# A gate pair made in the other layer's front, and value gathers that may land in idle u rows of the ring

## What was changed

Vectors 4 and 5 of layer 1 are computed one by one in layer 0's front, between the first attention units of the context, and no longer in layer 1's front; their broadcast moves to step 120 of layer 0's gathers. The last 16 v gathers of each layer may also take the eight u rows of the ring, and rows last used by a v gather count as eight places newer. Weight blocks that go into such u rows then wait for all sums, the first block of `KV1` waits for four sums fewer, and the output projection waits for each half of the turned attention by itself.

```diff
--- before.py
+++ after.py
@@ -169,9 +169,10 @@
     s += [("in", 0, 0, ctx), ("adaT", 0, 4, 2), ("adaD", 0, 4, 2), ("ada", 0, 6, 2)]
     s += [("poolA", CTX, 0), ("poolA", CTX, 1), ("tqk", 0, 2, "k"), ("tqk", 0, 3, "k"), ("poolA", CTX, 2), ("poolA", CTX, 3)]
     s += [("in", 0, 1, (2,)), ("rope", 0, 2, "q", 0), ("rope", 0, 2, "q", 1), ("in", 0, 1, (3,)), ("adaT", 0, 6, 2), ("adaD", 0, 6, 2)]
-    s += [("poolB", CTX, 0), ("poolB", CTX, 1), ("poolB", CTX, 2), ("poolB", CTX, 3), ("tqk", 0, 2, "q")]
-    s += att_close(0, CTX, 0, 6 * len(first), {0: [("rope", 0, 3, "q", 0)], 1: [("rope", 0, 3, "q", 1), ("ada", 0, 8, 2)], 2: [("tqk", 0, 3, "q")],
-                                               3: [("adaT", 0, 8, 2)], 4: [("adaD", 0, 8, 2)], 5: [("bc", 0, CTX, G1), ("ada", 1, 0, 2)],
+    s += [("poolB", CTX, 0), ("poolB", CTX, 1), ("poolB", CTX, 2), ("poolB", CTX, 3), ("tqk", 0, 2, "q"), ("ada", 1, 4, 1)]
+    s += att_close(0, CTX, 0, 6 * len(first), {0: [("rope", 0, 3, "q", 0), ("ada", 1, 5, 1), ("adaT", 1, 4, 1)],
+                                               1: [("rope", 0, 3, "q", 1), ("adaD", 1, 4, 1)],
+                                               2: [("tqk", 0, 3, "q"), ("adaT", 1, 5, 1), ("ada", 0, 8, 2)], 3: [("adaD", 1, 5, 1), ("adaT", 0, 8, 2)], 4: [("adaD", 0, 8, 2)], 5: [("bc", 0, CTX, G1), ("ada", 1, 0, 2)],
                                                7: [("adaT", 1, 0, 2)], 8: [("adaD", 1, 0, 2)]})
     s += [("out", 0, first, 0), ("outD", 0, first, 0), ("out", 0, first, 1), ("ada", 0, 10, 2), ("outD", 0, first, 1), *[("normA", 0, 2, t) for t in first],
           *[("normB", 0, 2, t) for t in first], ("adaT", 0, 10, 2), ("ada", 1, 2, 1), ("adaD", 0, 10, 2),
@@ -265,6 +266,7 @@
     put(f, 111, ("rope", 1, 0, "qk", 2))
     put(f, 113, ("tqk", 1, 0, "q"), ("tqk", 1, 0, "k"))
     att_wide(f, 1, PART, 114, 0, 8)
+    put(f, 120, ("bc", 1, LAT, G1))
     put(f, 127, ("mask", 1))
     return f
 
@@ -274,9 +276,8 @@
     first = (0,) if ALONE[1] else lat
     s = [("normA", 1, 1, 1), ("mask", 0), ("normB", 1, 1, 1), ("hT", 1, 1, second),
          ("in", 1, 2, second), ("rope", 1, 1, "k", 1), ("rope", 1, 1, "k", 2), ("tqk", 1, 1, "k")]
-    s += [("restA", 0), ("restM", 0), ("restE", 0), ("restA", 1), ("restM", 1), ("inV",), ("restB", 0), ("restE", 1), ("ada", 1, 4, 2),
-          ("restS", 0), ("restB", 1), ("restS", 1), ("restC", 0), ("restY", 0), ("restC", 1), ("adaT", 1, 4, 2), ("restT", 0), ("adaD", 1, 4, 2),
-          ("ada", 1, 6, 2), ("restY", 1), ("restT", 1), ("bc", 1, LAT, G1)]
+    s += [("restA", 0), ("restM", 0), ("restE", 0), ("restA", 1), ("restM", 1), ("inV",), ("restB", 0), ("restE", 1), ("ada", 1, 6, 2),
+          ("restS", 0), ("restB", 1), ("restS", 1), ("restC", 0), ("restY", 0), ("restC", 1), ("restT", 0), ("restY", 1), ("restT", 1)]
     s += [("out", 1, first, 0), ("adaT", 1, 6, 2), ("outD", 1, first, 0), ("out", 1, first, 1), ("adaD", 1, 6, 2), ("outD", 1, first, 1),
           ("normA", 1, 2, 0), ("ada", 1, 8, 2), ("normB", 1, 2, 0), ("hT", 1, 2, first), ("adaT", 1, 8, 2), ("adaD", 1, 8, 2)]
     return s + first_choice(1, first, [("ada", 1, 10, 2), ("adaT", 1, 10, 2)])
@@ -480,14 +481,18 @@
          *[(("wr", s, a), "uv"[a], STEPS1 + 33, STEPS1 + 65) for s in range(WSLOTS) for a in range(2)]]
 
 
+ENDS = (4 * 32, STEPS1 + 4 * 16)
+
+
 def gather_rows():
 
     rows, order, fills, used, last = {}, {}, {}, {}, {}
     base = {"u": [("ring", i) for i in range(NU)], "v": [("ring", NU + i) for i in range(NV)]}
 
     def place(kind, n, step):
-        now = [(r, -1) for r in base[kind]] + [(e[0], w) for w, e in enumerate(EXTRA) if e[1] == kind and e[2] <= step < e[3]]
-        row, w = min(now, key=lambda x: order.get(x, -1))
+        ending = kind == "v" and step in ENDS
+        now = [(r, -1) for r in base[kind]] + [(r, -1) for r in base["u"] if ending] + [(e[0], w) for w, e in enumerate(EXTRA) if e[1] == kind and e[2] <= step < e[3]]
+        row, w = min(now, key=lambda x: order.get(x, -1) + (8 if ending and used.get(x, "v")[0] == "v" else 0))
         order[row, w] = len(rows)
         fills[row] = fills.get(row, 0) + 1
         rows[kind, n] = (row, fills[row], used.get((row, w), w))
@@ -735,8 +740,6 @@
 
         def attended(l, st, tiles):
 
-            if (l, tiles) == (1, (0,)):
-                return "restT", 1
             return "attC", l, st, max(i for i, (tt, _) in enumerate(units(l)) if 2 * st + tt in tiles)
 
         def score_of(l, tile, h):
@@ -785,7 +788,7 @@
                     sp.wait_ge(scores_used.sem, scores_used.at(*choice(0, 2, 7)))
                     sp.dma_start(PM[:, :, :, :], t["pool_m"]).then_inc(loaded["pm"], 16)
                 if name == KV1 + (0,):
-                    sp.wait_ge(vsum, 32 * TOPK - 8)
+                    sp.wait_ge(vsum, 32 * TOPK - 12)
                 if before:
                     sp.wait_ge(*block_used(before))
                     if slot == 2 and AT[before[:-1]] < AT[KV1] <= AT[name[:-1]]:
@@ -793,6 +796,8 @@
                             sp.wait_ge(*emptied(("wr", 2, a), 6))
                 elif slot in RSLOTS[:4]:
                     sp.wait_ge(dotted, 32 * TOPK)
+                    if any(ROWS["v", 31 * TOPK + i][0] == ("ring", r) for i in range(TOPK) for r in (2 * RSLOTS.index(slot), 2 * RSLOTS.index(slot) + 1)):
+                        sp.wait_ge(vsum, 32 * TOPK)
                 elif slot in RSLOTS:
                     sp.wait_ge(vsum, 32 * TOPK)
                 elif slot == XSLOT:
@@ -1772,11 +1777,14 @@
                 elif kind == "out":
                     _, l, tiles, b = s
                     st = tiles[0] // 2
-                    pe.wait_ge(*evac(attended(l, st, tiles)))
+                    if (l, tiles) != (1, (0,)):
+                        pe.wait_ge(*evac(attended(l, st, tiles)))
                     if l == 0:
                         pe.wait_ge(*evac(("poolB", st, 3)))
                     begin(s)
                     for jh in range(2):
+                        if (l, tiles) == (1, (0,)):
+                            pe.wait_ge(*evac(("restT", jh)))
                         w = weights(s + (jh,))
                         for a, tile in enumerate(tiles):
                             for jj in range(4):
```

## The computation

```python
def reference(x, c, ctx, c_ctx, ada_w, ada_b, ...):
    for i in range(DEPTH):                      # DEPTH = 2
        need_ctx = i < DEPTH - 1
        mod = silu_c @ ada_w[i] + ada_b[i]      # 6 vectors of 1024; ada_w[i] is 1024 x 6144
        mod_c = silu_cc @ ada_w[i] + ada_b[i]
        sh1, sc1, g1, sh2, sc2, g2 = jnp.split(mod[:, None, :], 6, axis=-1)
        ...
        x = x + g1 * y_lat                      # g1 is the gate pair of the change (layer 1)
        h2 = modulate(rmsnorm(x, norm2_g[i]), sh2, sc2)
        ...

def peer(h, w_q, keys1, keys2, u_tab, v_tab):   # per chunk of 128 tokens
        ...                                     # top 16 of 128 x 128 experts for each of 8 heads
        u = u_tab[idx]                          # a row of 1024 for each token, head and choice
        a = jax.nn.gelu(jnp.einsum('chkd,cd->chk', u, xc), approximate=False)
        w = (g * a).astype(xc.dtype)
        return jnp.einsum('chk,chkd->cd', w, v_tab[idx])
```

## The kernel as it stood

| | |
|---|---|
| time, median of 3 runs | 2420.58 us (2420.24 to 2421.55) |
| the profiled execution | 2423.98 us, span 2422.2 us |
| TensorE matmul busy | 1399.4 us (58%) |
| VectorE busy | 1543.7 us (64%) |
| GpSimd busy | 1493.2 us (62%) |
| ScalarE busy | 359.4 us (15%) |
| moved by DMA | 936.90 MB, mean 387 GB/s; 805.40 MB of it by the gathers |
| chain that ended last | DMA 36%, POOL 21%, PE 20%, DVE 12%, issue 8% |

### One profiled run, no edit

One profiled execution on the slowest core, in us unless ns is written; L12 is line 12 of the kernel. 1 busy time (PEld: TensorE's weight loads), 2 busy tenths in 40 slices (PEclk: granted clock), 3 DMA queues, 4 the chain that ended last, 5 costly groups with the idle time before them and its releaser, 6 DMA issues.

```text
span 2422.2 us, 21617 instructions
## 1 busy us (share of the span) xinstructions
PE 1399.4 (58%) x6918; PEld 629.9 (26%) x6918; DVE 1543.7 (64%) x4024; ACT 359.4 (15%) x730; POOL 1493.2 (62%) x1546
## 2 busy tenths in 40 slices
PE   7998863456676574345434546569766465433334
PEld 3457420123323341012001112225433133100000
DVE  1339768878945756767776656523699646777543
ACT  1421210122301011010001002112122011000000
POOL 0005677677676766767777677620577776777772
PEclk9999886677787786677666867779977777556656
DMA  9867999999999999999999999997999999999997
GB/s 365 305 225 297 382 406 409 409 409 409 380 405 409 405 407 407 410 409 409 409 409 409 405 409 409 404 333 282 384 401 396 398 407 406 409 409 409 410 410 303
DMA packets 286800, 936.90 MB, mean 387 GB/s; under 512 B 27729, under 2 KB 28513, under 8 KB 286433
## 3 DMA queue, kind: packets, MB, share of 16 engines
q0 software_dynamic: 221184, 805.40, 84.0%
q1 hardware_dynamic: 64704, 129.78, 14.5%
q10 hardware_dynamic: 800, 0.34, 0.1%
HBM read 934.36 MB, written 1.05 MB: 386 GB/s over the span
## 4 chain that ended last, share of the span: by engine, by line
DMA 36%; POOL 21%; PE 20%; DVE 12%; issue 8%; ACT 2%; SPq 1%; DVEq 0%; POOLq 0%; ACTq 0%
DMA RING<-in_p_v,IDV 17%; POOL RING L864 15%; DMA RING<-in_p_u,IDX 9%; PE acc L1537 5%; DVE RING L945 4%; DMA BC<-in_p_v,IDV 3%; PE wk L1823 3%; DMA X<-in_p_v,IDV 3%; POOL WR L864 2%; PE wk L1783 2%; PE wk L1612 2%; PE wk L1798 2%; POOL BC L864 1%; PE wk L1568 1%; POOL H L864 1%
## 5 line engine op out<-in xcount | busy, mean ns | idle before, releaser
L945 DVE SCALAR_TENSOR_TENSOR RING<-RING,acc 128x1024 f32<-128x1024 f32 x576 | 687.8, 1219 | 285.5 <-DMA RING<-in_p_u,IDX 264.0
L1537 PE MATMUL acc<-RING,ST 128*32 128x512 f32 x2020 | 531.9, 915 | 511.1 <-DMA RING<-in_p_v,IDV 460.1
L864 POOL DMA_INDIRECT RING<-in_p_u,IDX x576 | 562.6, 977 | 417.8 <-DVE IDX L1264 190.0
L864 POOL DMA_INDIRECT RING<-in_p_v,IDV x505 | 490.4, 971 | 222.7 <-issue 140.5
L1537 PEld LDWEIGHTS acc<-RING,ST 128*32 128x32 f32 x2020 | 99.3, 145 | 740.3 <-issue 733.0
L1537 PE MATMUL acc<-WR,ST 128*32 128x512 f32 x428 | 161.6, 942 | 64.0 <-DMA BC<-in_p_v,IDV 55.7
L1537 PE MATMUL acc<-X,ST 128*32 128x512 f32 x304 | 125.2, 951 | 99.7 <-DMA RING<-in_p_v,IDV 99.7
L864 POOL DMA_INDIRECT H<-in_p_u,IDX x82 | 78.0, 952 | 122.7 <-DVE IDX L1264 96.0
L945 DVE SCALAR_TENSOR_TENSOR H<-H,acc 128x1024 f32<-128x1024 f32 x82 | 100.0, 1220 | 80.5 <-DMA H<-in_p_u,IDX 79.3
L864 POOL DMA_INDIRECT WR<-in_p_v,IDV x107 | 101.2, 946 | 41.2 <-issue 30.2
L1537 PE MATMUL acc<-BC,ST 128*32 128x512 f32 x156 | 79.6, 959 | 71.9 <-DMA X<-in_p_v,IDV 57.7
(11 more groups left out here) (269 smaller groups left out, 2539.2 us busy)
## 6 DMA issues: line engine op xcount, KB each, us to landing
RING<-in_ada_w SPq DMA_DIRECT2D x28, 1024.0 KB, 14.4
WR<-in_ada_w SPq DMA_DIRECT2D x19, 1024.0 KB, 10.5
WR<-in_p_w_q SPq DMA_DIRECT2D x18, 1024.0 KB, 12.7
RING<-in_p_w_q SPq DMA_DIRECT2D x10, 1024.0 KB, 7.8
RING<-in_p_u,IDX POOLq DMA_INDIRECT x576, 17.3
WR<-in_e_w_in SPq DMA_DIRECT2D x8, 1024.0 KB, 12.9
WR<-in_o_w_in SPq DMA_DIRECT2D x8, 1024.0 KB, 15.5
RING<-in_p_v,IDV POOLq DMA_INDIRECT x505, 18.2
```

Of the source, the lines that this page charges most:

```text
L864: pool.indirect_dma_start(out=row_at(row), out_offset=None, in_=tables[kind], in_offset=bass.IndirectOffsetOnAxis(ap=rows, axis=0)).then_i ...
L945: nc.vector.scalar_tensor_tensor(out=row_at(row), in0=row_at(row), scalar=1.0, in1=acc[:, 1, :], op0=ALU.mult, op1=ALU.mult, accum_out=A[: ...
L1537: ins = nc.tensor.matmul(acc[32 * g:32 * g + 32, 0, hf * 512:hf * 512 + 512], ST[:, c % 2, s, :], row_at(rows[g][0])[:, hf * 512:hf * 512 ...
```

## A guess before measuring

Bounds: layer 0's last gathers waiting for TensorE's sums, and TensorE's chains in both fronts. Tail -9, layer 1's front -6, layer 0's front +4.5, end -2 make -12.5 us: likeliest 2408 us, within 2399 to 2417 us.

## Timing with the edit

Run time stayed within half a per cent, up by 0.23%.

The changed kernel takes 2424.84 us (median of 22 runs), the kernel before 2419.53 us in the same comparison: the ratio is 1.0023, 95% interval 1.0016 to 1.0029. That is 5 us slower, where 12.5 us faster had been forecast. The profiled execution has a span of 2423.8 us against 2422.2 us. These spans lie closer together than the medians, as the profiled execution of the kernel before took 2423.98 us, 4.5 us over its median, and that of the changed kernel 2425.58 us, 0.7 us over: a stretch measured in one trace each can be off by some microseconds.

The account below looks back on a forecast made before the run.

Parts of the forecast that it names:

- Layer 0's front gets longer by 4.5 us: Layer 0's front, bound by TensorE: the gate pair's products (3.57 us) and turning (0.84 us) come back there, 4.5 us slower.
- The four added loads fit in idle time: Layer 0's front: the DMA engines run at 228 GB/s, so the gate pair's weight loads fit in idle time.
- shifted loads and late weights that stall TensorE: Strongest way to slower: late weights stall TensorE in layer 1's front, layer 0's later loads shift; 2430 us, slower 0.08.
- The tail of layer 0 gains 9 us: End of layer 0's gathers: the last sixteen wait for no sum of their own chunk, holes close, 9 us faster.
- windows of 339 and 280 GB/s: Layer 0's end, 1560 to 1600 us: rates below 409 GB/s were about 10 us of transfers never asked for.
- possible 14 us: Tail of layer 0: the most that could be gained there, of which 9 us were counted.
- Layer 1's front gains 6 us: Layer 1's front: the gate pair's products (3.57 us), turning (0.84) and broadcast (1.79) leave the chain, 6 us faster.
- The fewer loads pay for weights that wait for borrowed rows: Layer 1's front: 4 MB of gate pair weights go, which pays for weights that wait for the borrowed u rows.
- The end of the kernel gains 2 us: End of layer 1's gathers: the last gathers leave earlier, but the engines are nearly busy until then, 2 us faster.

## Looking back

### Why the prediction was wrong

**The main cause.** The kernel got 0.23% slower because the four weight blocks put into layer 0's front turned the round in which blocks take their slots. A block of the score stage of heads 6 and 7, which TensorE computes from 241 to 256 us, then lay in ring rows 14 and 15, where the seventh v gather wants to go. GpSimd, which issues in order, stood 14.9 us at this gather, and with it every gather behind. The DMA engines moved 144 GB/s and not 334 from 240 to 260 us, 9.3 us of transfers. From 300 to 1500 us they run at 401 to 409 GB/s in both kernels, so nothing is made up, and layer 0's last dot products came 15 us later: some 9 us by the slots, 5.4 us by the longer front. With the blocks put back into their slots, and all else of the change kept, those dot products came 9.3 us sooner and the kernel took 2416.5 us and not 2424.8; with only the slots turned in the kernel before, they came 9.0 us later and it took 2428.3 us and not 2418.1.

**Layer 0's front gets longer by 4.5 us: right, and 0.9 us short.** The output projection of the context started at 139.61 us and not at 134.24, 5.4 us later:

```profile
134.24 27.73 PE wk L1783 x64
```

```profile
139.61 27.73 PE wk L1791 x64
```

**The four added loads fit in idle time: true of bandwidth, and the step that failed.** The DMA engines had room there (228 GB/s, then 238). What the loads use up is not only bandwidth but places, and the forecast priced the first and not the second. It named shifted loads and late weights that stall TensorE as its way to a slower kernel, and gave a slower kernel a chance of 0.08. What came was the reverse: a weight block stayed too long in rows that a gather wanted, and the engine that stood was GpSimd. Which block lies in which row when the gathers begin follows from the program alone.

**The tail of layer 0 gains 9 us: wrong.** From a landmark near the last dot products to the last update of X the kernel took 48.4 us before and 47.2 us changed. This gain is within the scatter of the traces: over all kernels that were run the stretch is 46.4 to 48.4 us without borrowed rows in layer 0 and 47.1 to 48.0 us with them. With the borrowed rows alone the kernel took 2417.9 us against 2418.1. The holes in the issue of the gathers did close, as forecast: before, GpSimd stood 5.57 and 5.48 us for sums between the last v gathers, and changed 0.76 us at most.

```profile
1576.11 0.94 POOL L864 DMA_INDIRECT RING<-in_p_v,IDV  x1 [5.57 <-PE acc L1537]
1586.25 0.94 POOL L864 DMA_INDIRECT RING<-in_p_v,IDV  x1 [5.48 <-PE acc L1537]
```

```profile
1601.53 0.94 POOL L869 DMA_INDIRECT RING<-in_p_v,IDV  x1 [0.76 <-PE acc L1542]
```

What failed is the step from issue to landing. Counted from the landmark, the last gather went out 9.6 us earlier (24.2 us and not 33.8) and landed 0.8 us earlier (43.7 and not 44.5): it took 19.6 us and not 10.7. The forecast read windows of 339 and 280 GB/s as transfers that had not been asked for. Against 409 GB/s the two windows lack 9.7 us of transfers, so 9 us counted on nearly all of it, and the "possible 14 us" of the forecast has no row behind it. Read in half microseconds those windows contain plateaus at 25 GB/s. This is the rate line of the kernel before from 1572 to 1592 us in 40 slices:

```profile
GB/s 418 410 401 393 320 213 139 90 49 25 25 123 123 303 426 246 303 295 320 360 328 352 361 369 295 123 25 33 25 25 25 74 164 172 393 361 385 418 369 360
```

And of the changed kernel from 1612 to 1628 us:

```profile
GB/s 379 394 384 374 405 384 399 374 389 343 164 77 26 20 31 20 26 31 20 31 20 26 31 20 26 26 26 26 26 26 26 26 26 0 0 0 0 92 92 189
```

409 / 16 is 25.6, so 25 GB/s is what one of the sixteen DMA engines moves. Fifteen had finished and one went on, and a gather counts as landed only with its last part: the changed kernel's last one landed at 1622.3 us, and the rate had been at this level since 1616.8 us. That one engine lags is worked out from the rates; the trace does not name it. The queues from 1617.5 to 1622 us agree, as their shares of the sixteen engines' time add up to 6.4%, and one sixteenth is 6.25%:

```profile
q0 software_dynamic: 20, 0.07, 3.8%
q1 hardware_dynamic: 22, 0.05, 2.6%
```

They show too that this engine was shared: 20 packets are of the gather and 22 of weight loads for layer 1. That earlier requests leave the end of the slowest engine where it is fits the 9.6 and 0.8 us above; no run takes the lagging engine away. The Trainium skill, "DMA: Bandwidth & Descriptors", section "Why a DMA increments its semaphore by 16 and not by 1", states that the engines of one DMA finish independently and that only the full count of 16 means that all data landed. These plateaus agree: the gather landed 5.5 us after the rate had fallen to that of one engine. Its section "Latency and other measured facts" says that DMA engines 7 and 15 are usually slower than the others; no run here shows which one it was.

**Layer 1's front gains 6 us: right.** From the last update to layer 1's first gather it took 82.3 us before and 74.6 us changed, 7.7 us less. Of these, 1.9 us went again at the second gather, which stood 2.2 us for a score block in its ring row; to there the gain is 5.8 us. With the gate pair moved, no borrowed rows and the slots as before, the first gather came after 74.6 us too, and that kernel was 6.0 us faster than before (0.9974, 0.9965 to 0.9984, or 3.9 to 8.5 us). The two fronts together give only 0.4 to 2.3 us of it, so the rest, some 4 us, lies elsewhere. The forecast had no term for it. In the traces it lies behind the second gather of layer 1: 718.2 us remain there, against 723.4 to 726.7 us in three kernels that keep the pair in layer 1. There GpSimd's longest wait for an input projection, whose weights lie in ring rows, was 9.7 us before and 4.5 us with the pair moved. Four fewer loads of 1 MB, 10 us of all engines at 409 GB/s, are a likely reason that no run isolated.

**The fewer loads pay for weights that wait for borrowed rows: wrong.** Beside the moved pair the borrowing cost 4.3 us (2416.5 us with it, 2412.1 without, slots as before in both). In layer 0 alone it gave about the same, 2416.3 us, in layer 1 alone 2414.4. The loads into the borrowed rows went out at 1617.25 us and not at 1601.58, and GpSimd's wait for that input projection was 9.4 and not 4.5 us. The front itself did not get longer (77.0 us with, 77.7 us without, to the second gather), so TensorE was not stalled there, as the forecast had feared; the stretch behind it did, by 3.3 us (721.5 against 718.2). That the longer wait is the whole of this cost is argued and not shown.

**The end of the kernel gains 2 us: not seen.** The last gather went out 8.0 us earlier, at 2390.08 and not 2398.12 us, and landed at 2412.8 and not 2410.6 us, in a span 1.6 us longer: as in layer 0, earlier issue did not bring an earlier landing. Against the kernel before, the kernel that borrows in layer 1 alone, with pair and slots as above, was at 0.9985 (0.9975 to 0.9994), and the one that borrows nowhere at 0.9974 (0.9965 to 0.9984).

Of the two halves of the change, then, the moved pair is worth 6 us and the borrowed rows give nothing alone and cost 4 us beside it; the turned slots cost 7 to 10 us, and without them the whole is no slower than before (0.9994, 0.9984 to 1.0003).

### What to carry to other kernels

When buffers are dealt out in a round, any inserted load changes the buffer of every later one: before pricing the load, list who holds the rows that the next phase wants, and when it lets go of them. Where a phase runs at the DMA engines' full rate, as here at 401 to 409 GB/s, microseconds lost at its start come back at its end one for one (9.3 us of transfers lost, 9.0 and 9.3 us later). And before calling a low rate in a coarse window a want of requests, read it in half-microsecond slices: a plateau at one sixteenth of the full rate speaks for one lagging engine, and here requests that went out 9.6 us earlier landed only 0.8 us earlier.

### What the hardware showed that was not expected

Where the queue of gathers runs dry, the rate falls first to 25 GB/s, one sixteenth of 409, and only then, if at all, to nothing. It stayed there for 1 to 2.5 us between gathers, and for 8.4 us after the last gather of layer 0 was issued in the changed kernel. The changed kernel with its weight blocks put back into the slots of the kernel before stayed there for 7.5 us, from 1600 to 1620 us in 40 slices:

```profile
GB/s 393 385 393 389 393 397 385 389 389 385 393 385 360 217 135 86 49 29 25 25 25 29 25 25 25 25 25 29 25 25 25 25 0 0 0 0 49 53 217 393
```

The last gather there, out at 1593.07 us, took 20.3 us to land; in the same kernel without borrowed rows the last one went out at 1602.43 us and took 9.1. The median from issue to landing over the whole kernel is 17 to 18 us; how much of that is the lag of one engine no run here shows, and the mean share of the sixteen does not tell it.
